# A hybrid decoder block: the retention output norm rewritten, PSUM banks reassigned, the mixer's stages reordered

## The chip, the cores and the metric

The kernel runs on the 8 cores of one Trainium2 chip. Each core computes one of the 8 batch entries, with no exchange between cores. The metric is the device time of the slowest core in microseconds; less is better.

## The reference

One layer of a decoder block on x (8, 4096, 1024), float32. Cut to what matters here:

```python
h = h + 0.5 * swiglu(rmsnorm(h, ffn1_norm), w1, w3, w2)          # D_FF = 2816
proj = rmsnorm(h, mix_norm) @ w_in                               # 1024 -> 2560
u_pool, q, k, v, g = split(proj)                                 # 512 columns each
a = pool_mixer(u_pool, pool_w, pool_scale)                       # windows 2, 4, 8, 16
b = retention(q, k, v, g, ret_norm)
h = h + concat([a, b]) @ w_out
h = h + 0.5 * swiglu(rmsnorm(h, ffn2_norm), ...)
return rmsnorm(h, final_norm)

# in retention, per chunk of 128 tokens and per head of 128 channels:
o = o_intra + o_cross
o = o * rsqrt(mean(o * o, axis=-1) + EPS)      # the output norm, per head
return silu(g) * (o * gain)
```

## The kernel before

Each core works through 4096 tokens in 8 tiles of 512. A tile is 4 token blocks of 128 (`tt`), which are also the 4 chunks of the retention (`c`). For each tile the phases are: feed-forward A (`ffn_phase_a`, L404: 352 matmuls at L414), feed-forward B (L427, matmuls at L434) with the norm (`norm_tt`, L373) and the transposes to `xnT` (`tr_tt`, L388) of each block, the mixer (L443), then the same two feed-forward phases with the second set of weights, and the final norm (L676). Weights are converted to bf16 once at the start, into a scratch area in DRAM, and streamed from there through a ring of 16 slots by DMAs on SyncE's queue (`issue_load`, L338).

The order of the work is written by hand. A small tracker (`Sched`, L53) appends each operation to the list of its engine, and each engine runs its list in order. A `Buf` stands for a tile or a PSUM bank as a whole: an operation that writes it waits for the last writer and for all readers since, whatever part of the tile each touches. Two TensorE operations never wait for each other.

There are 8 PSUM banks of 128x512 float32 (`psum[0..7]`, `ps` in the profile). The mixer's steps, by engine:

- `proj(c)` (L471): 80 matmuls into banks 0 to 4. ScalarE copies out `up_tok`, q, k, `v_tok` and the gate (L505, from bank 4). GpSimd (POOL) applies the rotary embedding to q and multiplies the gate by its gain into `sgb`, VectorE (DVE) applies the rotary embedding to k, with scratch in `rB[:,1,:]`.
- `stage_a(c)` (L511): 8 transposes into bank 5, copied to `qkT` by VectorE (L521); 4 matmuls into bank 6, and the running state R on VectorE (L528 to L532).
- `stage_b(c)` (L535): the scores in bank c % 2 and the mask on VectorE, into `PT` (L544).
- `stage_c(c)` (L549): 8 matmuls (L554, L558) into bank 2 or 3, then the output norm: four Squares with accumulator on ScalarE (L563, each followed by an accumulator read), one Sqrt (L567), a reciprocal (L570) and four products on VectorE (L573), into `btok`. The Squares' own output goes to `junk`, which the tracker doesn't follow.
- `stage_d(c)` (L579): 4 transposes of `btok` into one half of bank 5, copied by ScalarE into `mixT` (L587).
- `pool1(g)` (L592): 8 matmuls with band matrices for each of 4 groups, into bank 7 or 4, copied by ScalarE (L608). `pool2(g)` (L611): one matmul into bank 6 or 7, copied with a scale by ScalarE (L616).
- `wout_tt(tt)` (L620): 32 matmuls of the output projection for a block (L626) into banks 4, 5 or 6, 7, and two additions into h on VectorE (L633).

The calls at L638 to L674 set the order. `norm_tt` is a Square and a Sqrt on ScalarE, a reciprocal and a product on VectorE (L383, into `xnb`). `tr_tt(tt)` uses bank tt % 2; ScalarE copies for even tt (L398), VectorE for odd tt (L401).

Of the kernel before, what the change touches and what calls it, by code (L numbers as in the profile page):

```python
# [15 lines left out]
NTT = 4  # L16
# [141 lines left out]
def build_nc(ntiles=S // T):  # L158
# [27 lines left out]
    with es:  # L186
# [38 lines left out]
        btok = sb("btok", [128, 2, 512], BF)  # L225
        ossq = sb("ossq", [128, 2, 4], F32)
        ort = sb("ort", [128, 2, 4], F32)
        orinv = sb("orinv", [128, 2, 4], F32)
# [47 lines left out]
        B_btok = [Buf(), Buf()]  # L276
        B_ossq = [[Buf() for _ in range(4)] for _ in range(2)]
        B_ort = [Buf(), Buf()]
        B_orinv = [Buf(), Buf()]
# [108 lines left out]
        def tr_tt(tt):  # L388
            bank = tt % 2
# [53 lines left out]
        def mixer(ti, hb, tr3_pending):  # L443
# [105 lines left out]
            def stage_c(c):  # L549
                n = gn[c]  # L550
                bank = 2 + c % 2
# [265 lines left out]
```

How the kernel before makes its waits and increments, by code:

```python
    def emit(self, eng, h):  # L134
        waited = {}
        for o in self.ops[eng]:
            need = {}
            for d in o.deps:
                k = d.sem.num
                if waited.get(k, 0) >= d.val:
                    continue
                if k not in need or need[k][1] < d.val:
                    need[k] = (d.sem, d.val)
            for k, (sem, val) in need.items():
                h.wait_ge(sem, val)
                waited[k] = val
            if o.fn is None:
                continue
            r = o.fn(h)
            if o.ndma:
                assert len(r) == o.ndma
                for ins in r:
                    ins.then_inc(o.sem, 16)
            elif o.needed:
                r.then_inc(o.sem, 1)
```

## Time and profile before

| | us |
|---|---|
| median of 3 runs | 2981.05 |
| lowest and highest run | 2975.43, 3345.24 |
| the profiled execution | 2968.33 |
| its span on the slowest core | 2966.6 |
| spans of the 8 cores | 2958.2 to 2966.6 |
| TensorE busy in the span | 2478.8 (84%) |
| VectorE, ScalarE, GpSimd busy | 876.8, 750.7, 266.2 |

The profile shows one execution on the slowest core. PE is TensorE's matmuls, PEld its weight loads, DVE VectorE, ACT ScalarE, POOL GpSimd. A row of a timeline gives a start and a length in us, the line of the kernel, what is written and read, and how often the instruction repeats; in brackets stands how long the engine was idle before it and what ended that. A start is counted from the start of the span. The last of the 8 mixers runs from about 2735 to 2832 us.

### The profile page before, as it was taken

How to read it: one execution, taken by the hardware profiler on the slowest of the kernel's cores; microseconds unless marked ns; L12 is line 12 of the kernel's file. 1: busy time of each engine (PE TensorE's matmuls, PEld its weight loads, DVE VectorE, ACT ScalarE, POOL GpSimd, SP SyncE). 2: the span in 40 equal slices, each digit the busy share in tenths (PEclk: the TensorE clock that was granted, in tenths of full speed). 3: DMA queues.
4: the chain of work that ended last, by engine and by line, in shares of the span. 5: the costliest groups of instructions: out<-in, count | busy, mean ns of one | idle time of the engine just before them, and what ended most of it. 6: DMA issues, size and time to landing. Idle time of an engine off the chain costs nothing.

```text
span 2966.6 us, 39207 instructions; the slowest of 8 cores (2958.2 to 2966.6 us)
## 1 busy us (share of the span) xinstructions
PE 2478.8 (84%) x14044; PEld 1341.5 (45%) x14044; DVE 876.8 (30%) x1329; ACT 750.7 (25%) x1577; POOL 266.2 (9%) x289
## 2 busy tenths in 40 slices
PE   2743537999799987999799987999799997999797
PEld 1211334444644464444644464444644464444643
DVE  1100223222523243222523243222523244222522
ACT  1000213222422133222422133222422133222421
POOL 2100140000200030000300030000300030000300
PEclk9876767999899997999899997999899997999899
DMA  9999999674244643374244632364244633464341
GB/s 162 172 162 163 158 130 177 160 248 132 79 143 147 203 128 99 123 240 132 87 142 142 210 124 97 128 235 133 91 141 133 220 115 102 132 206 122 99 136 42
DMA packets 176461, 429.96 MB, mean 145 GB/s; under 512 B 13328, under 2 KB 76944, under 8 KB 176272
## 3 DMA queue, kind: packets, MB, share of 16 engines
q1 hardware_dynamic: 104928, 368.17, 39.6%
q0 software_dynamic: 71344, 59.28, 15.4%
q8 instruction: 117, 1.92, 0.3%
q14 instruction: 72, 0.59, 0.1%
HBM read 453.12 MB, written 58.72 MB: 173 GB/s over the span
## 4 chain that ended last, share of the span: by engine, by line
PE 71%; issue 15%; DVE 6%; ACT 4%; POOL 2%; DMA 1%; DVEq 0%; ACTq 0%; SPq 0%; POOLq 0%
PE ps L414 39%; PE ps L434 18%; PE ps L479 7%; PE ps L626 3%; POOL scr L329 2%; PE ps L392 1%; DMA gain_cur<-gains 1%; ACT xnb L375 1%; ACT rB L563 1%; DVE btok L573 1%; DVE h L633 1%; DVE xnb L383 1%; ACT actT L496 1%; DVE rB L460 1%; DVE xnT L401 1%
## 5 line engine op out<-in xcount | busy, mean ns | idle before, releaser
L414 PE MATMUL ps<-xnT,ring 128*128 128x512 bf16 x5632 | 1258.5, 387 | 75.1 <-DMA ring<-scr 67.6
L414 PEld LDWEIGHTS ps<-xnT,ring 128*128 128x128 bf16 x5632 | 558.2, 99 | 772.2 <-issue 134.5
L434 PE MATMUL ps<-ring,actT 128*128 128x512 bf16 x2816 | 623.7, 382 | 56.8 <-DMA ring<-scr 56.8
L421 DVE TENSOR_TENSOR actT<-silu,ps 128x512 bf16<-128x512 f32 x352 | 241.4, 688 | 1050.1 <-PE ps L414 1015.1
L419 ACT ACTIVATE silu<-ps 128x512 f32<-128x512 f32 x352 | 210.3, 597 | 1018.2 <-PE ps L414 1018.0
L434 PEld LDWEIGHTS ps<-ring,actT 128*128 128x128 bf16 x2816 | 274.5, 98 | 390.3 <-issue 69.7
L479 PE MATMUL ps<-ring,xnT 128*128 128x256 bf16 x2560 | 304.3, 282 | 27.5 <-DVE xnT L401 15.9
L479 PEld LDWEIGHTS ps<-ring,xnT 128*128 128x128 bf16 x2560 | 257.0, 101 | 69.1 <-issue 31.5
L375 ACT ACTIVATE xnb<-h 128x1024 bf16<-128x1024 f32 x96 | 101.0, 1052 | 475.5 <-DVE h L438 355.2
L438 DVE SCALAR_TENSOR_TENSOR h<-ps,h 128x512 f32<-128x512 f32 x128 | 88.4, 691 | 415.5 <-PE ps L434 414.6
L392 PE MATMUL ps<-ident,xnb 128*128 128x128 bf16 x832 | 69.9, 235 | 132.3 <-DVE xnb L383 71.5
L383 DVE SCALAR_TENSOR_TENSOR xnb<-h,rstd,gain_cur 128x1024 bf16<-128x1024 f32 x96 | 123.3, 1284 | 71.3 <-DMA gain_cur<-gains 60.4
L370 POOL DMA_DIRECT2D y<-h x8 | 6.5, 816 | 1410.0 <-DVE actT L421 706.8
L626 PE MATMUL ps<-ring,actT 128*128 128x256 bf16 x1024 | 132.6, 293 | 0.3
L392 PEld LDWEIGHTS ps<-ident,xnb 128*128 128x128 bf16 x832 | 57.2, 105 | 151.6 <-issue 142.8
L626 PEld LDWEIGHTS ps<-ring,actT 128*128 128x128 bf16 x1024 | 105.9, 105 | 22.0 <-issue 3.9
L458 POOL TENSOR_TENSOR rB<-actT,rope 128x256 f32<-128x256 f32 x32 | 23.5, 736 | 916.1 <-ACT actT L489 916.1
L398 ACT ACTIVATE xnT<-ps 128x1024 bf16<-128x1024 bf16 x56 | 56.7, 1013 | 109.0 <-PE ps L392 109.0
L583 PE MATMUL ps<-ident,btok 128*128 128x128 bf16 x128 | 19.1, 303 | 68.3 <-DVE btok L573 68.3
L517 PE MATMUL ps<-ident,qrot 128*128 128x128 bf16 x128 | 12.7, 224 | 73.3 <-POOL qrot L467 62.6
L680 ACT ACTIVATE rB<-h 128x1024 bf16<-128x1024 f32 x32 | 33.6, 1051 | 138.0 <-DVE h L438 74.6
L458 DVE TENSOR_TENSOR rB<-actT,rope 128x256 f32<-128x256 f32 x32 | 14.6, 455 | 162.4 <-ACT actT L496 162.4
(78 smaller groups left out, 1337.9 us busy)
## 6 DMA issues: line engine op xcount, KB each, us to landing
ring<-scr SPq DMA_DIRECT2D x640, 512.0 KB, 8.1
h<-x SPq DMA_DIRECT2D x8, 2048.0 KB, 10.5
y<-h POOLq DMA_DIRECT2D x8, 2048.0 KB, 15.4
gain_cur<-gains SPq DMA_DIRECT2D x24, 512.0 KB, 7.1
scr<-w1a POOLq DMA_DIRECT2D x11, 512.0 KB, 80.8
scr<-w3a POOLq DMA_DIRECT2D x11, 512.0 KB, 92.6
scr<-w2a POOLq DMA_DIRECT2D x11, 512.0 KB, 127.9
scr<-w1b POOLq DMA_DIRECT2D x11, 512.0 KB, 87.9
```

What stands on the lines that cost most here:

```text
L329: return [e.dma_start(out=dst, in_=src)]
L375: sc.op("act", lambda e: e.activation(out=xnb[:, tt, :], in_=h[:, tt, :], func=AF.Square, accum_out=ssq[:, tt:tt + 1]), reads=[B_h[hb][tt] ...
L383: sc.op("dve", lambda e: e.scalar_tensor_tensor(out=xnb[:, tt, :], in0=h[:, tt, :], scalar=rstd[:, tt:tt + 1], in1=gain_cur[:], op0=ALU.mu ...
L392: sc.op("pe", lambda e, kc=kc: e.transpose(out=pbf[:, kc * 128:(kc + 1) * 128], in_=xnb[:, tt, kc * 128:(kc + 1) * 128], identity=ident[:] ...
L398: sc.op("act", lambda e: e.activation(out=dst, in_=src, func=AF.Copy), reads=[B_P[bank]], writes=[B_xnT[tt]])
L414: sc.op("pe", lambda e, wv=wv, kc=kc, j=j, pbk=pbk: e.matmul(out=psum[pbk][:], lhsT=wv[:, kc, j * 128:(j + 1) * 128], rhs=xnT[:, kc, :], s ...
L419: sc.op("act", lambda e, pa=pa, st=st: e.activation(out=silu_t[st][:], in_=psum[pa][:], func=AF.Silu), reads=[B_P[pa]], writes=[B_silu[st]])
L421: sc.op("dve", lambda e, pb=pb, st=st, f=f: e.tensor_tensor(out=actT[:, f, :], in0=silu_t[st][:], in1=psum[pb][:], op=ALU.mult), reads=[B_ ...
L434: sc.op("pe", lambda e, wv=wv, f=f, dh=dh, bank=bank: e.matmul(out=psum[bank][:], lhsT=actT[:, f, tt * 128:(tt + 1) * 128], rhs=wv[:, f % ...
L438: sc.op("dve", lambda e, dh=dh, bank=bank: e.scalar_tensor_tensor(out=h[:, tt, dh * 512:(dh + 1) * 512], in0=psum[bank][:], scalar=0.5, in ...
L479: sc.op("pe", lambda e, wv=wv, kc=kc, bi=bi, half=half: e.matmul(out=psum[bi][:, half * 256:(half + 1) * 256], lhsT=xnT[:, kc, c * 128:(c ...
L626: sc.op("pe", lambda e, wv=wv, j=j, cg=cg, bank=bank: e.matmul(out=psum[bank][:, (cg % 2) * 256:(cg % 2 + 1) * 256], lhsT=mixT[:, j, tt * ...
```

## The change

The output norm of `stage_c` is rewritten. `stage_c` gets four banks (2, 3, 6, 7), `pool1` gets banks 4 and 5, `pool2` banks 0 and 1, and `wout_tt` banks 2, 3 and 6, 7. `btok` and the small statistics get one copy per chunk. All of `stage_c` comes ahead of `pool2`, and all of `stage_d` behind it. In the output projection the transposes of a block come later, each into a bank of its own. No DMA is added or moved against the matmuls that read its slot.

```diff
-        btok = sb("btok", [128, 2, 512], BF)
+        btok = sb("btok", [128, 4, 512], BF)
...
-        def tr_tt(tt):
-            bank = tt % 2
+        def tr_tt(tt, bank=None):
+            if bank is None:
+                bank = tt % 2
...
             def stage_c(c):
                 n = gn[c]
-                bank = 2 + c % 2
+                bank = (2, 3, 6, 7)[c]
...
-                for hh in range(H):
-                    sc.op("act", lambda e, hh=hh: e.activation(
-                        out=junk[:, hh * 128:(hh + 1) * 128], in_=psum[bank][:, hh * 128:(hh + 1) * 128],
-                        func=AF.Square, accum_out=ossq[:, p2, hh:hh + 1]),
-                        reads=[B_P[bank]], writes=[B_ossq[p2][hh]])
-                sc.op("act", lambda e: e.activation(out=ort[:, p2, :], in_=ossq[:, p2, :], func=AF.Sqrt, bias=eps_t[:],
+                osq = rB[:, 1, :]
+                sc.op("act", lambda e: e.activation(out=osq, in_=psum[bank][:], func=AF.Square),
+                      reads=[B_P[bank]], writes=[B_rB[1]])
+                sc.op("dve", lambda e: e.tensor_reduce(
+                    out=ossq[:, c, :], in_=osq.rearrange("p (h e) -> p h e", h=H), axis=mybir.AxisListType.X,
+                    op=ALU.add),
+                    reads=[B_rB[1]], writes=[B_ossq[c]])
+                sc.op("act", lambda e: e.activation(out=ort[:, c, :], in_=ossq[:, c, :], func=AF.Sqrt, bias=eps_t[:],
                                                     scale=1.0 / 128),
...
-                for hh in range(H):
-                    sc.op("dve", lambda e, hh=hh: e.scalar_tensor_tensor(
-                        out=btok[:, p2, hh * 128:(hh + 1) * 128], in0=psum[bank][:, hh * 128:(hh + 1) * 128],
-                        scalar=orinv[:, p2, hh:hh + 1], in1=sgb[:, c, hh * 128:(hh + 1) * 128],
-                        op0=ALU.mult, op1=ALU.mult),
-                        reads=[B_P[bank], B_orinv[p2], B_sgb[c]], writes=[B_btok[p2]])
+                sc.op("dve", lambda e: e.reciprocal(out=orinv[:, c, :], in_=ort[:, c, :]),
+                      reads=[B_ort[c]], writes=[B_orinv[c]])
+                sc.op("dve", lambda e: e.tensor_tensor(
+                    out=osq.rearrange("p (h e) -> p h e", h=H), in0=psum[bank][:].rearrange("p (h e) -> p h e", h=H),
+                    in1=orinv[:, c, :].unsqueeze(2).broadcast_to([128, H, 128]), op=ALU.mult),
+                    reads=[B_P[bank], B_orinv[c]], writes=[B_rB[1]])
+                sc.op("pool", lambda e: e.tensor_tensor(out=btok[:, c, :], in0=osq, in1=sgb[:, c, :], op=ALU.mult),
+                      reads=[B_rB[1], B_sgb[c]], writes=[B_btok[c]])
...
             def pool1(g):
-                bank = 7 if g % 2 == 0 else 4
+                bank = 4 + g % 2
...
             def pool2(g):
-                bank2 = 6 + (g % 2)
+                bank2 = g % 2
...
             def wout_tt(tt):
+                wb = (2, 3) if tt % 2 == 0 else (6, 7)
                 for cg in range(4):
-                    bank = 4 + (tt % 2) * 2 + cg // 2
+                    bank = wb[cg // 2]
...
             stage_c(0)
             stage_b(2)
             stage_c(1)
-            stage_d(0)
             stage_b(3)
             stage_c(2)
-            stage_d(1)
+            stage_c(3)
             for g in range(4):
                 pool2(g)
-            stage_c(3)
+            stage_d(0)
+            stage_d(1)
             stage_d(2)
             stage_d(3)
-            for tt in range(NTT):
-                wout_tt(tt)
-                norm_tt(hb, tt)
-                if tt >= 1:
-                    tr_tt(tt - 1)
+            wout_tt(0)
+            norm_tt(hb, 0)
+            wout_tt(1)
+            norm_tt(hb, 1)
+            wout_tt(2)
+            norm_tt(hb, 2)
+            tr_tt(0, bank=0)
+            wout_tt(3)
+            norm_tt(hb, 3)
             for _ in range(4):
                 issue_load()
-            tr_tt(3)
+            tr_tt(1, bank=1)
+            tr_tt(2, bank=4)
+            tr_tt(3, bank=5)
```

The lines of the changed kernel lie up to ten higher than those of before (L563 is L564, L608 is L611, L616 is L619, L587 is L590, L626 is L630).

ScalarE's list in the first tile's mixer, from pool1's second copy to the copies of stage d; `ps` with its number is the bank read, `ort` the Sqrt's output. Before:

```order
L608 ACTIVATE actT<-ps4 128x512 [waits sem_pe]
L563 ACTIVATE rB,ossq<-ps2 128x128 [waits sem_pe]
L563 ACTIVATE rB,ossq<-ps2 128x128 x3
L567 ACTIVATE ort<-ossq,eps_t 128x4 [waits sem_act]
L563 ACTIVATE rB,ossq<-ps3 128x128 [waits sem_pe]
L563 ACTIVATE rB,ossq<-ps3 128x128 x3
L567 ACTIVATE ort<-ossq,eps_t 128x4 [waits sem_act]
L587 ACTIVATE actT<-ps5 128x4x128 [waits sem_pe]
L563 ACTIVATE rB,ossq<-ps2 128x128 [waits sem_pe]
```

and in the changed kernel:

```order
L611 ACTIVATE actT<-ps5 128x512 [waits sem_pe]
L564 ACTIVATE rB<-ps2 128x512 [waits sem_pe,sem_dve]
L570 ACTIVATE ort<-ossq,eps_t 128x4 [waits sem_dve]
L564 ACTIVATE rB<-ps3 128x512 [waits sem_pe,sem_dve,sem_pool]
L570 ACTIVATE ort<-ossq,eps_t 128x4 [waits sem_dve]
L564 ACTIVATE rB<-ps6 128x512 [waits sem_pe,sem_dve,sem_pool]
L570 ACTIVATE ort<-ossq,eps_t 128x4 [waits sem_dve]
L564 ACTIVATE rB<-ps7 128x512 [waits sem_pe,sem_dve,sem_pool]
L570 ACTIVATE ort<-ossq,eps_t 128x4 [waits sem_dve]
L619 ACTIVATE actT<-ps0,pscale_t 128x512 [waits sem_pe]
```

Four Squares per chunk have become one; from the second chunk on it waits for GpSimd too. Pool1's second copy reads bank 5 instead of 4. The copies of stage d have moved behind all of these.

TensorE's list at the end of the same mixer: the transposes of stage d (`btok`), the output projection (`ring,actT`) and the transposes of the normed blocks (`xnb`), to the next phase's first matmuls. Before:

```order
L583 MATMUL ps<-ident,btok 128x128 x8
L626 MATMUL ps<-ring,actT 128x256 x64
L392 MATMUL ps<-ident,xnb 128x128 x8
L626 MATMUL ps<-ring,actT 128x256 x32
L392 MATMUL ps<-ident,xnb 128x128 x8
L626 MATMUL ps<-ring,actT 128x256 x32
L392 MATMUL ps<-ident,xnb 128x128 x16
L414 MATMUL ps<-xnT,ring 128x512 x352
```

and in the changed kernel:

```order
L616 MATMUL ps<-actT,poolw_t 128x512 x4
L586 MATMUL ps<-ident,btok 128x128 x16
L630 MATMUL ps<-ring,actT 128x256 x96
L393 MATMUL ps<-ident,xnb 128x128 x8
L630 MATMUL ps<-ring,actT 128x256 x32
L393 MATMUL ps<-ident,xnb 128x128 x24
L415 MATMUL ps<-xnT,ring 128x512 x352
```

All 16 transposes of `btok` stand together now, behind pool2 (L616); three blocks of the output projection run without transposes between them, and three blocks' transposes come at the end.

## Rows read from the trace of the kernel before

**Rows 1.** The page's chain that ended last, shares by engine

```profile
PE 71%; issue 15%; DVE 6%; ACT 4%; POOL 2%; DMA 1%; DVEq 0%; ACTq 0%; SPq 0%; POOLq 0%
```

**Rows 2.** TensorE's waits, 640 to 2966 us: total us, times, longest us

```profile
PE ps L583 <- DVE btok L573: 59.8, 21, 4.2
PE ps L392 <- DVE xnb L383: 46.9, 28, 4.6
```

**Rows 3.** Timeline of TensorE, last tile: start us, us, engine, line, op [idle, releaser]

```profile
2783.17 0.38 PE L517 MATMUL ps<-ident,qrot 128*128 128x128 bf16 x4 [1.32 <-DVE qkT L521]
...
2783.99 0.61 PE L539 MATMUL ps<-qkT 128*128 128x128 bf16 x8
...
2799.22 1.16 PE L613 MATMUL ps<-actT,poolw_t 128*128 128x512 bf16 x2 [0.64 <-ACT actT L616]
...
2805.34 0.58 PE L583 MATMUL ps<-ident,btok 128*128 128x128 bf16 x4 [3.68 <-DVE btok L573]
2805.72 9.38 PE L626 MATMUL ps<-ring,actT 128*128 128x256 bf16 x64
...
2816.42 3.66 PE L626 MATMUL ps<-ring,actT 128*128 128x256 bf16 x32
```

**Rows 4.** Timeline of VectorE, last tile, same columns

```profile
2782.35 0.68 DVE L521 COPY qkT<-ps 128x1024 bf16<-128x1024 bf16 x1
...
2784.86 0.68 DVE L521 COPY qkT<-ps 128x1024 bf16<-128x1024 bf16 x1
...
2792.24 0.18 DVE L570 RECIPROCAL orinv<-ort 128x4 f32<-128x4 f32 x1 [3.57 <-ACT ort L567]
2792.60 1.72 DVE L573 SCALAR_TENSOR_TENSOR btok<-ps,orinv,sgb 128x128 bf16<-128x128 f32 x4 [0.18 <-DVE orinv L570]
```

**Rows 5.** Timeline of ScalarE, last tile, same columns

```profile
2789.33 0.28 ACT L563 ACTIVATE rB<-ps 128x128 bf16<-128x128 f32 x1 [6.78 <-PE ps L558]
...
2790.55 1.28 ACT L567 ACT_TABLE_LOAD   x1
2791.84 0.30 ACT L567 ACTIVATE ort<-ossq,eps_t 128x4 f32<-128x4 f32 x1
...
2798.40 1.26 ACT L616 ACTIVATE actT<-ps,pscale_t 128x512 bf16<-128x512 f32 x2
2799.91 1.27 ACT L616 ACTIVATE actT<-ps,pscale_t 128x512 bf16<-128x512 f32 x2 [0.25 <-PE ps L613]
...
2802.63 0.30 ACT L567 ACTIVATE ort<-ossq,eps_t 128x4 f32<-128x4 f32 x1
...
2806.08 0.60 ACT L587 ACTIVATE actT<-ps 128x512 bf16<-128x512 bf16 x1 [2.49 <-PE ps L583]
```

**Rows 6.** Single lines, all 8 tiles: duration ns min/median/max

```profile
L507 POOL TENSOR_TENSOR sgb<-sg,retg_b x32: 1262/1447/1718, 415.1 to 2780.7; 128x512 bf16<-128x512 f32 x32
...
L544 DVE TENSOR_TENSOR PT<-ps,mask_t x32: 678/679/690, 445.5 to 2796.8; 128x512 bf16<-128x512 f32 x32
...
L532 DVE CAST Rbf<-R x32: 427/427/1306, 418.7 to 2787.0; 128x512 bf16<-128x512 f32 x32
...
L505 ACT ACTIVATE sg<-ps x32: 597/597/598, 344.9 to 2779.0; 128x512 f32<-128x512 f32 x32
```

**Rows 7.** Timeline of VectorE, output projection of the last tile

```profile
2815.74 1.48 DVE L633 TENSOR_TENSOR h<-ps,h 128x512 f32<-128x512 f32 x2
...
2820.42 1.48 DVE L633 TENSOR_TENSOR h<-ps,h 128x512 f32<-128x512 f32 x2
...
2825.10 0.68 DVE L401 COPY xnT<-ps 128x1024 bf16<-128x1024 bf16 x1
```

**Rows 8.** TensorE after idle; then a window: length, busy of each engine, PEclk, DMA

```profile
2734.99 1.01 PE L392 MATMUL ps<-ident,xnb 128*128 128x128 bf16 x8 [3.11 <-ACT xnT L398]
...
2752.85 7.15 PE L479 MATMUL ps<-ring,xnT 128*128 128x256 bf16 x64 [2.27 <-DVE xnT L401]
...
2788.20:2805.70 17.50, 8.40 (x60) 6.14 (x61) 7.89 (x23) 11.04 (x44) 0.00 (x0) 0.50 0.21 60
```

More of the change, by code:

```diff
@@ L224, in build_nc @@
         Rbf = sb("Rbf", [128, 5, 512], BF)
-        btok = sb("btok", [128, 2, 512], BF)
-        ossq = sb("ossq", [128, 2, 4], F32)
-        ort = sb("ort", [128, 2, 4], F32)
-        orinv = sb("orinv", [128, 2, 4], F32)
+        btok = sb("btok", [128, 4, 512], BF)
+        ossq = sb("ossq", [128, 4, 4], F32)
+        ort = sb("ort", [128, 4, 4], F32)
+        orinv = sb("orinv", [128, 4, 4], F32)
         junk = rB[:].rearrange("p a b -> p (a b)").bitcast(BF)[:, 0:D]
@@ L275, in build_nc @@
         B_Rbf = [Buf() for _ in range(5)]
[L276 to L279, printed above, removed]
+        B_btok = [Buf() for _ in range(4)]
+        B_ossq = [Buf() for _ in range(4)]
+        B_ort = [Buf() for _ in range(4)]
+        B_orinv = [Buf() for _ in range(4)]
         Bq32 = [B_act[12 + 0], B_act[12 + 1]], [B_act[12 + 2], B_act[12 + 3]]
@@ L561, in stage_c @@
                         reads=[B_qkT[c], B_Rbf[n % 5]], writes=[B_P[bank]])
-                for hh in range(H):
-                    sc.op("act", lambda e, hh=hh: e.activation(
-                        out=junk[:, hh * 128:(hh + 1) * 128], in_=psum[bank][:, hh * 128:(hh + 1) * 128],
-                        func=AF.Square, accum_out=ossq[:, p2, hh:hh + 1]),
-                        reads=[B_P[bank]], writes=[B_ossq[p2][hh]])
-                sc.op("act", lambda e: e.activation(out=ort[:, p2, :], in_=ossq[:, p2, :], func=AF.Sqrt, bias=eps_t[:],
-                                                    scale=1.0 / 128),
-                      reads=B_ossq[p2] + [B_eps], writes=[B_ort[p2]])
@@ L570, in stage_c @@
-                sc.op("dve", lambda e: e.reciprocal(out=orinv[:, p2, :], in_=ort[:, p2, :]),
-                      reads=[B_ort[p2]], writes=[B_orinv[p2]])
-                for hh in range(H):
-                    sc.op("dve", lambda e, hh=hh: e.scalar_tensor_tensor(
-                        out=btok[:, p2, hh * 128:(hh + 1) * 128], in0=psum[bank][:, hh * 128:(hh + 1) * 128],
-                        scalar=orinv[:, p2, hh:hh + 1], in1=sgb[:, c, hh * 128:(hh + 1) * 128],
-                        op0=ALU.mult, op1=ALU.mult),
-                        reads=[B_P[bank], B_orinv[p2], B_sgb[c]], writes=[B_btok[p2]])
+                osq = rB[:, 1, :]
@@ new lines, in stage_c @@
+                sc.op("act", lambda e: e.activation(out=osq, in_=psum[bank][:], func=AF.Square),
[5 more added lines that the diff above has]
+                sc.op("act", lambda e: e.activation(out=ort[:, c, :], in_=ossq[:, c, :], func=AF.Sqrt, bias=eps_t[:],
+                                                    scale=1.0 / 128),
+                      reads=[B_ossq[c], B_eps], writes=[B_ort[c]])
@@ L584, in stage_d @@
                         out=pbf[:, p2 * 512 + hh * 128: p2 * 512 + (hh + 1) * 128],
-                        in_=btok[:, p2, hh * 128:(hh + 1) * 128], identity=ident[:]),
-                        reads=[B_btok[p2], B_cbf], writes=[B_P[5]])
+                        in_=btok[:, c, hh * 128:(hh + 1) * 128], identity=ident[:]),
+                        reads=[B_btok[c], B_cbf], writes=[B_P[5]])
                 sc.op("act", lambda e: e.activation(
@@ L631, in wout_tt @@
                 for dh in range(2):
-                    bank = 4 + (tt % 2) * 2 + dh
+                    bank = wb[dh]
                     sc.op("dve", lambda e, dh=dh, bank=bank: e.tensor_tensor(
```

## The prediction

> **What bounds the kernel now.** I read the page's chain of work first [rows 1]: TensorE carries 71% of it, so its work in the feed-forward stages is the time, and a change to the mixer counts only where TensorE stands still. TensorE's waits after the start-up [rows 2] show where: over seven tiles it waits 59.8 us for `btok` (8.5 per tile) and 46.9 us for `xnb` (6.7 per tile); no DMA is among its waits there. Then I read the timelines of the last tile, engine by engine [rows 3 to 5, 7]; the other tiles repeat them to 0.1 us. From 2783 to 2805.7 the three engines run a relay: nearly every step waits for one on another engine. The retention stretch has TensorE at a granted clock of 0.50 [rows 8], busy 8.4 of 17.5 us. So not the busy time of ScalarE or VectorE bounds this stretch (11.0 and 7.9 us of 17.5 there), but the length of the chain of dependent steps. From 2805.7 on the output projection runs, then the norm of each token block. I count what the change does to that chain, in one tile, then times eight.
>
> **Part A, the banks of pool1.** Before, pool1 used banks 7 and 4, both free. Now groups 1 and 3 use bank 5, which holds the transposes of chunk 2 until VectorE has copied them: L521 ends at 2782.35 + 0.68 = 2783.03 [rows 4]. So group 1 starts at 2783.17, where the transposes of chunk 3 start now (the same release, 0.14 later) [rows 3]. Then come, on the same bank: group 1's eight matmuls (0.61, as L539 x8), release of ScalarE 0.10, its copy 0.60, back to TensorE 0.14, group 3's matmuls 0.61, 0.10 + 0.60 + 0.14 again, then chunk 3's eight transposes, 0.61, and 0.10 to VectorE: 2786.8. Before, VectorE took that copy at 2784.86, as soon as it was free [rows 4]. VectorE waits behind it with the whole state update and both masks, so all of the retention moves by **1.9 us**. That is with TensorE at full clock. An idle stretch of 2.27 us left it there, after one of 3.11 us it ran x8 in 1.01 us instead of 0.61 [rows 8]; the new idle stretch is about 3 us. At half clock three steps grow by 0.4: 3.1 us. I take the middle, **2.5 us**. Group 0's bank 4 must wait for L505, which ended beside it; that costs some tenths which the longer wait behind it hides.
>
> **Part B, the output norm.** Removed per chunk: four Squares with accumulator reads on ScalarE, four products on VectorE (1.72 us) [rows 4]. Added: one Square over 128x512, a reduction and a 128x512 product on VectorE, a 128x512 product on GpSimd. All of these pass through one scratch tile, `rB[:,1,:]`: the Square of chunk c+1 writes it and so waits until GpSimd's product of chunk c has read it (the order shows that wait on sem_pool). Before, the squares of different chunks shared only an untracked junk area. So four chunks now run strictly one after the other. One period:
> release to ScalarE 0.15, Square 0.60 (as L505 [rows 6]), to VectorE 0.10 [rows 4, 5], reduction 0.68, to ScalarE 0.10, Sqrt 0.30, to VectorE 0.10, reciprocal and its own wait 0.36 (2792.24 to 2792.60 [rows 4]), product 0.68 (as L544), to GpSimd 0.15, product 1.26: **4.48 us**. The two steps at GpSimd are taken as 0.15, since the other releases in these rows lie between 0.10 and 0.15.
> The reduction is not in the trace. Its bounds are the nearest VectorE rows over 512 elements: 0.43 (L532, a cast) and 0.68 (L544) [rows 6]; I take 0.68, the row whose operation also does arithmetic. The Trainium skill ("VectorE: DVE Perf Modes", section "The perf-mode tier table") says that the reduction has only the single-rate mode, while copies of fp32 may run at twice that: by that rule it is 0.68, and a sum with 0.43 would be 8 us lower in all. GpSimd's product: L507, of the same size, has a shortest of 1.26 and a median of 1.45 [rows 6], the latter while VectorE works on SBUF tiles; here VectorE runs at most a mask from PSUM beside it, so 1.26. The Trainium skill ("SBUF — State Buffer", section "SBUF: two separate sides") has GpSimd blocked by a VectorE operation in a two-port mode or with two SBUF inputs; the mask has one, so by that rule 1.26; at 1.45 the sum would be 5 us higher.
> From the first Square to the end of the fourth Sqrt it was 2789.33 to 2802.93, 13.6 us [rows 5]. Now the first chunk takes 0.60 + 0.10 + 0.68 + 0.10 + 1.28 (the table load, which still stands ahead of the first Sqrt) + 0.30 = 3.06, then three periods, 13.44: 16.5 us. **+2.9 us**; with a reduction of 0.43 it is +1.9, with GpSimd at 1.45 it is +3.5.
>
> **Part C, pool2 and the transposes behind stage c.** Before, stage d of chunks 0 to 2 and all of pool2 lay in the waits of the retention. Now all of them stand behind the fourth stage c. On ScalarE the four copies of pool2 follow the fourth Sqrt (which ends at S), two by two as now: a pair 1.26, TensorE's second pair starts 0.82 after the first copy, and from first copy to the end of the fourth it was 2798.40 to 2801.2, 2.8 us [rows 3, 5]. That is about what the last GpSimd product needs (S + 2.6), so pool2 alone is hidden. But then stage d runs four times on bank 5, and the tracker lets no transpose of the next chunk start before ScalarE has copied the last: 0.74 from transpose to copy (2805.34 to 2806.08), 0.60 copy, 0.14 back. Chunk 0's copy ends at S + 3.2, chunk 1's transposes start at S + 3.3, and with 1.48 each chunk 3's start at S + 6.25. Before, they started at S + 2.4 (2802.93 to 2805.34) [rows 3, 5]. **+3.8 us.** What follows them, 0.38 later, is the output projection, unchanged in length: 9.38 us for two blocks' worth [rows 3], part of it at half clock, as now.
>
> **Part D, the tail.** The transposes of `xnb` no longer stand between the output projections, and the waits of 0.6 to 0.9 us ahead of three of them go. It looks like 2 us. But VectorE sets the pace: its additions start at 2815.74 and 2820.42, every 4.68 us, since the next pair stands behind `xnb` of the block before [rows 7], while TensorE needs 3.66 us for a block [rows 3]. TensorE will be early and wait longer ahead of the last transposes (6 us instead of 4.6). Only the copy L401 ahead of the last additions (2825.10 to 2825.70) leaves that chain: **-0.6 us**. If instead TensorE set the pace, it would be -2.9; -0.6 by these rows.
>
> **Sum.** 2.5 + 2.9 + 3.8 - 0.6 = 8.6 us per tile. Tile 0 has the same waits (it too waits for no DMA after its retention), so times eight: **+69 us**. Ends: 1.9 + 1.9 + 3.8 - 0.6 = 7.0 (56 us) and 3.1 + 3.5 + 3.8 - 0.6 = 9.8 (78 us). The profiled execution took 2968.3 (span 2966.6 and 1.7 around it) and would take 3037. The lowest of the runs is 2975.4, the median 2981.1; from their middle, 2978, I get **3047 us**, +2.3%.
>
> **Rivals.**
> 1. Not slower by over 2%: the short chain. Place: the relay of part B and the wait of part A. If the reduction costs what the cast does (0.43) and TensorE keeps its full clock through the new wait, the sum is 7.0 per tile, +56 us, 3034: within 2%. It decides at 7.4 us per tile (59.5 us). For it: TensorE kept the clock after 2.27 us of idleness. Against: the arithmetic of L544 over 512 elements takes 0.68.
> 2. Not slower at all: occupancy. If ScalarE's and VectorE's busy time bounded the retention, one Square for four (0.60 for 1.1) and 1.4 for 1.9 us on VectorE per chunk would give -2 us per tile, with part D -2.6, so -21 us, 2957. Against it: both engines idle more than a third of that stretch, and the wait for GpSimd is in the order. It would need the scratch tile's wait to be short, under 1 us per chunk.
> 3. The tail gains in full (-2.9 instead of -0.6): 6.3 per tile, +50 us, 3028. Against: the 4.68 us.
> 4. A longer relay: half clock in part A, GpSimd at 1.45 or more: 9.8 per tile and over, +78 to +88 us, 3056 to 3066. For it: most rows of L507 are at 1.45.
>
> **How the numbers follow.** Forecast 0.52, rival 1 0.20, rival 2 0.02, rival 3 0.05, rival 4 0.21. About 2% (60 us) is what a measurement of this kernel can tell from no change. Rivals 1 and 3 are within it; of the forecast's own spread nearly all lies above. So slower 0.73, same 0.26, faster 0.01. The range goes from rival 3 down to a little below (3022), since several small errors may add up, and up to 3068.
>
> **What would show it.** In the profile after: TensorE waiting in pool1's second group for VectorE's copy of chunk 2, about 3 us, and VectorE waiting some 2 us for chunk 3's transposes; the four Squares 4.5 us apart, each released by GpSimd; four stage-d copies about 1.5 us apart and TensorE waiting for ScalarE before each; additions in the tail still 4.7 us apart, one long wait of 6 us ahead of the last transposes; TensorE's feed-forward stretches as long as before. Squares less than 3.6 us apart would prove part B wrong; transposes of stage d back to back would prove part C wrong; additions 4.1 us apart, part D.

## The result, and the profile after

The changed kernel takes 3043.25 us (median of 8 runs, 3040.4 to 3051.1). Against the kernel before in the same comparison the ratio is 1.0217, 95% interval 1.0201 to 1.0233: slower. Executions in which the cores of one die ran long at a lower granted clock (four of the 8 of the kernel before, whose plain median is therefore 3007.21) are left out of this ratio and of all those below, and where too few others were left, no ratio is given. The ratio is worth about 65 us. The profiled execution took 3042.67 us, against 2968.33 before, which was quicker than any of those 8: +74.3 us. I had forecast +69. The total agrees better than the steps do, so the steps come first.

The page of the changed kernel: its span, and the chain that ended last.

```profile
span 3041.1 us, 39000 instructions; the slowest of 8 cores (3028.7 to 3041.1 us)
...
PE 69%; issue 15%; DVE 7%; ACT 5%; POOL 3%; DVEq 0%; DMA 0%; ACTq 0%; POOLq 0%; SPq 0%
```

GpSimd's share of the chain has gone from 2 to 3%, VectorE's from 6 to 7% and ScalarE's from 4 to 5% [rows 1]: the relay of short steps has grown, not TensorE's work. TensorE's waits after the start-up (us in total, times, longest):

```profile
PE ps L555 <- DVE PT L545: 62.1, 21, 3.5
PE ps L393 <- DVE xnb L383: 45.2, 14, 4.1
PE ps L616 <- ACT actT L619: 38.7, 7, 5.5
...
PE ps L601 <- DVE qkT L522: 20.1, 7, 2.9
PE ps L586 <- ACT actT L590: 19.5, 21, 1.0
```

The wait for `btok` [rows 2] is gone, but only by name. In its place stand the wait of stage c for the mask (62.1; it was 25.3), of pool2 for ScalarE (38.7; it was 4.7), of pool1 for the copy out of bank 5 (20.1) and of stage d for ScalarE's copies (19.5). The last mixer on TensorE, from pool1's second group to the next phase:

```profile
2849.04 0.22 PE L601 MATMUL ps<-bands,up_tok 128*128 128x128 bf16 x1 [2.87 <-DVE qkT L522]
...
2851.93 0.58 PE L518 MATMUL ps<-ident,qrot 128*128 128x128 bf16 x4 [0.84 <-ACT actT L611]
...
2874.08 1.16 PE L616 MATMUL ps<-actT,poolw_t 128*128 128x512 bf16 x2 [5.53 <-ACT actT L619]
...
2876.67 0.58 PE L586 MATMUL ps<-ident,btok 128*128 128x128 bf16 x4 [1.00 <-ACT actT L590]
...
2879.63 0.58 PE L586 MATMUL ps<-ident,btok 128*128 128x128 bf16 x4 [0.90 <-ACT actT L590]
2880.01 13.24 PE L630 MATMUL ps<-ring,actT 128*128 128x256 bf16 x96
...
2904.70 1.01 PE L393 MATMUL ps<-ident,xnb 128*128 128x128 bf16 x8 [4.08 <-DVE xnb L383]
```

Pool1 waits 2.87 us where it did not wait; chunk 3's transposes run at half clock (x4 in 0.58) where they ran in 0.38 [rows 3]. Pool2's second pair waits 5.53 us; stage d then goes one chunk per 1.48 us, each waiting for ScalarE's copy. Ahead of the last transposes TensorE waits 4.08 us, and 2.38 us ahead of the ones before them; I had named one wait of 6. ScalarE beside it:

```profile
2857.57 0.60 ACT L564 ACTIVATE rB<-ps 128x512 f32<-128x512 f32 x1 [5.79 <-PE ps L559]
...
2863.09 0.60 ACT L564 ACTIVATE rB<-ps 128x512 f32<-128x512 f32 x1 [2.47 <-POOL btok L579]
...
2867.34 0.60 ACT L564 ACTIVATE rB<-ps 128x512 f32<-128x512 f32 x1 [2.47 <-POOL btok L579]
...
2871.58 0.60 ACT L564 ACTIVATE rB<-ps 128x512 f32<-128x512 f32 x1 [2.46 <-POOL btok L579]
2873.07 0.30 ACT L570 ACTIVATE ort<-ossq,eps_t 128x4 f32<-128x4 f32 x1 [0.88 <-DVE ossq L566]
```

Every Square from the second on was released by GpSimd (L579). The second starts 5.52 us after the first, as the table load lies between; the third and the fourth 4.25 us after the one before. From the first Square to the end of the fourth Sqrt it is 15.8 us (13.6 before [rows 5]), and from there to the last transposes 6.26 us (2873.37 to 2879.63; 2.4 before). The new operations, single lines (ns min/median/max):

```profile
L566 DVE TENSOR_REDUCE ossq<-rB x32: 685/686/686, 444.9 to 2872.3; 128x4 f32<-128x512 f32 x32
```

```profile
L579 POOL TENSOR_TENSOR btok<-rB,sgb x32: 1151/1154/1162, 448.5 to 2874.6; 128x512 bf16<-128x512 f32 x32
```

The tail on VectorE: additions still 4.68 us apart, as before [rows 7].

```profile
2890.41 1.48 DVE L637 TENSOR_TENSOR h<-ps,h 128x512 f32<-128x512 f32 x2
...
2895.09 1.48 DVE L637 TENSOR_TENSOR h<-ps,h 128x512 f32<-128x512 f32 x2
```

And the place that I had not looked at, the projection. TensorE, then a window over the projections of chunks 0 and 1 (length, busy of TensorE, weight loads, VectorE, ScalarE, GpSimd, then granted clock, DMA share, GB/s), first after, then the same stretch before:

```profile
2799.07 0.61 PE L393 MATMUL ps<-ident,xnb 128*128 128x128 bf16 x8 [3.11 <-ACT xnT L399]
2801.00 11.61 PE L480 MATMUL ps<-ring,xnT 128*128 128x256 bf16 x80 [1.32 <-ACT xnT L399]
...
2817.28 8.58 PE L480 MATMUL ps<-ring,xnT 128*128 128x256 bf16 x64 [2.49 <-DVE xnT L402]
```

```profile
2801.00:2825.90 24.90, 22.41 (x172) 18.25 (x173) 7.32 (x8) 9.74 (x22) 9.07 (x9) 0.82 0.41 145
```

```profile
2737.30:2760.10 22.80, 20.51 (x173) 17.34 (x174) 7.25 (x8) 9.64 (x22) 8.64 (x9) 0.90 0.43 154
```

The same 160 projection matmuls, with a granted clock of 0.82 over 24.9 us against 0.90 over 22.8. The 64 matmuls behind the wait take 8.58 us instead of 7.15 [rows 8], which is full clock.

But the changed kernel does not always do this. One tile earlier, on the same core, behind the same three waits:

```profile
2455.18 1.01 PE L393 MATMUL ps<-ident,xnb 128*128 128x128 bf16 x8 [3.11 <-ACT xnT L399]
2457.52 10.99 PE L480 MATMUL ps<-ring,xnT 128*128 128x256 bf16 x80 [1.32 <-ACT xnT L399]
...
2473.19 7.15 PE L480 MATMUL ps<-ring,xnT 128*128 128x256 bf16 x64 [2.49 <-DVE xnT L402]
```

Here the projection takes 41.6 us, as in the kernel before. I counted the projections of tiles 2 to 8 on all eight cores, 56 for each kernel. Before, all take 40.8 to 42.0 us. After, 28 are short (41.0 to 42.2 us) and 28 long (43.6 to 43.8). Behind a short one it takes 11.3 us from pool1 to stage c, behind a long one 10.6 (medians), so part of the difference comes back. The slowest core, which sets the time, has six long projections of seven; cores 2 and 7 have one each.

I read the starts of these stretches on TensorE in all tiles of the slowest core. Medians over tiles 2 to 8, in us; the last row is the median of the seven intervals from one projection's start to the next:

| stretch | before | after | |
|---|---|---|---|
| end of feed-forward B to the projection | 5.9 | 5.5 | -0.4 |
| projection, four chunks | 41.4 | 43.7 | +2.3 |
| projection to pool1, pool1 to stage c | 0.5 + 8.9 | 0.9 + 10.85 | +2.3 |
| stage c to the output projection | 17.6 | 23.6 | +6.0 |
| output projection to feed-forward A | 26.75 | 26.65 | -0.1 |
| feed-forward A | 78.3 | 78.8 | +0.5 |
| tile to tile | 334.6 | 344.75 | +10.2 |

The rows add up to 10.6; the feed-forward phases between are some 0.4 shorter. Over the eight cores the median tile is 344.2 us (before: 334.4).

The first tile is not like the others. The second projection starts 2.0 us later than before (4.5 by the medians of the cores), not some 10, since the first tile's start-up, in which the projection takes 102.9 us (105.2 before), 61.3 of them one wait (62.6 before), differs from core to core by 5 to 8 us. From there to the end it is 72.5 us more. Together this makes the +74.

### The profile page after: what moved, and what is told of

Same layout as the page of the kernel before. It is cut to its first block, busy times and chain, and to the rows that moved or that the text cites. A ratio compares the mean times of both kernels' runs of the same rounds, so it can differ in the third digit from the quotient of the medians.

```text
span 3041.1 us, 39000 instructions; the slowest of 8 cores (3028.7 to 3041.1 us)
## 1 busy us (share of the span) xinstructions
PE 2506.5 (82%) x14044; PEld 1357.3 (45%) x14044; DVE 879.7 (29%) x1265; ACT 737.1 (24%) x1353; POOL 301.9 (10%) x321
## 4 chain that ended last, share of the span: by engine, by line
PE 69%; issue 15%; DVE 7%; ACT 5%; POOL 3%; DVEq 0%; DMA 0%; ACTq 0%; POOLq 0%; SPq 0%
PE ps L415 38%; PE ps L435 18%; PE ps L480 7%; PE ps L630 3%; POOL scr L329 2%; ACT xnb L375 1%; DVE h L637 1%; PE ps L393 1%; POOL btok L579 1%; DVE ossq L566 1%; ACT actT L497 1%; ACT rB L564 1%; DVE rB L461 1%; DVE actT L463 1%; DVE rB L575 1%
## 5 line engine op out<-in xcount | busy, mean ns | idle before, releaser
L480 PE MATMUL ps<-ring,xnT 128*128 128x256 bf16 x2560 | 316.5, 289 | 28.4 <-DVE xnT L402 17.4
L480 PEld LDWEIGHTS ps<-ring,xnT 128*128 128x128 bf16 x2560 | 263.4, 104 | 75.4 <-issue 31.8
L630 PE MATMUL ps<-ring,actT 128*128 128x256 bf16 x1024 | 134.9, 298 | 0.3
L630 PEld LDWEIGHTS ps<-ring,actT 128*128 128x128 bf16 x1024 | 108.2, 107 | 23.8 <-issue 3.9
L459 POOL TENSOR_TENSOR rB<-actT,rope 128x256 f32<-128x256 f32 x32 | 23.6, 737 | 926.2 <-ACT actT L490 926.2
L555 PE MATMUL ps<-v_tok,PT 128*128 128x128 bf16 x128 | 29.4, 304 | 70.8 <-DVE PT L545 70.8
L459 DVE TENSOR_TENSOR rB<-actT,rope 128x256 f32<-128x256 f32 x32 | 22.4, 699 | 171.4 <-ACT actT L497 92.2
L637 DVE TENSOR_TENSOR h<-ps,h 128x512 f32<-128x512 f32 x64 | 44.1, 689 | 93.0 <-PE ps L630 90.5
L518 PE MATMUL ps<-ident,qrot 128*128 128x128 bf16 x128 | 14.0, 239 | 68.0 <-POOL qrot L468 61.3
```

Of the source, the lines that this page charges most:

```text
L480: sc.op("pe", lambda e, wv=wv, kc=kc, bi=bi, half=half: e.matmul(out=psum[bi][:, half * 256:(half + 1) * 256], lhsT=xnT[:, kc, c * 128:(c ...
L630: sc.op("pe", lambda e, wv=wv, j=j, cg=cg, bank=bank: e.matmul(out=psum[bank][:, (cg % 2) * 256:(cg % 2 + 1) * 256], lhsT=mixT[:, j, tt * ...
L637: sc.op("dve", lambda e, dh=dh, bank=bank: e.tensor_tensor(out=h[:, tt, dh * 512:(dh + 1) * 512], in0=psum[bank][:], in1=h[:, tt, dh * 512 ...
```

## The experiments

"A tile" below is this tile-to-tile median of the profiled execution; the ratio is from the timed runs, against the kernel before.

**1. Pool1 back on its banks.** The changed kernel with

```diff
-                bank = 4 + g % 2
+                bank = 7 if g % 2 == 0 else 4
```

> The changed kernel with pool1 back on banks 7 and 4 alone. Theory (bank 5 makes pool1 wait for VectorE's copy): in the changed kernel's last tile VectorE stands idle 2.23 us ahead of the copy of chunk 3, since TensorE waited 2.87 us in pool1. Without it that copy follows at once, the first stage-c matmul comes 1.9 us sooner after pool1's first, so 15 to 19 us less in all: ratio to before about 1.016. Rival (the wait is hidden behind the longer relay that follows): under 5 us less, ratio 1.020 to 1.022.

Measured: a tile 341.6 instead of 344.75; pool1 to stage c 8.9 again. Ratio 1.014, interval 1.007 to 1.021; too wide to decide by itself, but the profile (3.1 us per tile) is on the theory's side: 2.3 at the place, and 0.8 in the tail and the next phase, where the matmuls behind the wait ran faster (96 of the output projection in 12.72 us instead of 13.24).

**2. Two scratch tiles.** The changed kernel with

```diff
-                osq = rB[:, 1, :]
+                osq = rB[:, c % 2, :]
```

and the same index in the tracked buffer.

> The changed kernel with the norm's scratch alternating between rB[:,0,:] and rB[:,1,:], nothing else. Theory (one scratch tile makes the four chunks' norms strictly serial, 4.25 us from Square to Square): the Square of chunk c+1 no longer waits for GpSimd's product of chunk c, and VectorE's own list sets the pace: reduction 0.69, to Sqrt and back 0.50, reciprocal 0.28, product 0.60, mask 0.60, so 2.7 us per chunk from reduction to reduction. Three periods save 4.7 us per tile, about 37 us: ratio about 1.009. Rival (the pace is set by the engines' releases anyway, VectorE's list being in order): under 1 us per chunk saved, ratio 1.014 or more.

Measured: ratio 1.0065 (1.0033 to 1.0098), a tile 337.9. ScalarE:

```profile
2818.17 0.60 ACT L564 ACTIVATE rB<-ps 128x512 f32<-128x512 f32 x1 [5.39 <-PE ps L559]
...
2821.13 0.58 ACT L564 ACTIVATE rB<-ps 128x512 f32<-128x512 f32 x1
...
2824.21 0.60 ACT L564 ACTIVATE rB<-ps 128x512 f32<-128x512 f32 x1 [0.33 <-PE ps L559]
...
2828.34 0.30 ACT L570 ACTIVATE ort<-ossq,eps_t 128x4 f32<-128x4 f32 x1 [0.88 <-DVE ossq L566]
```

The Squares start about 3 us apart and no longer wait for GpSimd; the second starts right behind the table load. From the first to the end of the fourth Sqrt it is 10.5 us instead of 15.8. The shared scratch tile alone cost 5.3 us per tile there. The projection, too, is shorter (41.95 us), though nothing was changed there.

**3. Four banks for stage d.** The changed kernel with

```diff
-                pbf = psum[5][:].bitcast(BF)
+                db = (4, 5, 0, 1)[c]
+                pbf = psum[db][:].bitcast(BF)
```

> The changed kernel with stage d's four chunks in banks 4, 5, 0 and 1 instead of all in bank 5. Theory (bank 5 tracked as a whole makes transposes and copies alternate, 1.48 us per chunk, 6.26 us from the fourth Sqrt to the last transposes): the transposes stand ready, the four copies follow each other 0.5 to 0.6 us apart behind pool2's, and the output projection starts some 3 us sooner per tile, 24 us in all: ratio about 1.014. Rival (the copies on ScalarE, four of pool2 and four of stage d, are the limit by themselves): under 1 us per tile, ratio 1.019 or more.

Measured: ratio 1.0098 (1.0052 to 1.0143), a tile 341.2. TensorE:

```profile
2847.22 1.91 PE L587 MATMUL ps<-ident,btok 128*128 128x128 bf16 x16
2848.93 1.06 PE L631 MATMUL ps<-ring,actT 128*128 128x256 bf16 x4
2850.91 9.33 PE L631 MATMUL ps<-ring,actT 128*128 128x256 bf16 x84 [0.92 <-ACT actT L591]
```

All 16 transposes run in one piece, and stage c to the output projection takes 20.3 us instead of 23.6. As four matmuls of the output projection run ahead, and it then waits 0.92 us for the copies, some 2.4 of these 3.3 us are gained; I had expected 3. This tile time is the slowest core's, some of whose projections take 42.2 and 43.7 us; on five of the eight cores all projections of tiles 2 to 8 take 41.2 to 41.5 and a tile 337.9 to 338.1.

**4. The norm alone.** The kernel before with only the new `stage_c` norm, on its two buffers.

> The kernel before with only the output norm rewritten (one Square, reduction, product, GpSimd's product, scratch rB[:,1,:]), its banks, buffers and order as they were. Theory (the serial norm costs by itself): Square to Square 4.25 us where it was 3.6 us on average, the last Sqrt comes 2.2 us later, and the last transposes another 0.6 us later, as GpSimd's product stands in place of VectorE's four: about +2.8 us per tile, +22 us: ratio 1.006 to 1.009. Rival (the norm alone would be a gain, the new order spoils it): ratio 1.000 or below. TensorE's waits for stage d in between may add 1 us per tile, since stage b and c of later chunks stand behind them.

Measured: ratio 1.0042, interval 0.9984 to 1.0099, which decides nothing; a tile 337.9, +3.3, of it +3.5 between stage c and the output projection (21.1). The Squares of chunks 1 and 2 again wait for GpSimd (4.24 us apart). By the profile the norm alone costs 3.5 us there, more than the 2.8 that I expected.

**5. The order alone.** The kernel before with four banks for stage c, pool2 and all of stage d behind it, and the copies of `btok` and the statistics that this needs.

> The kernel before with only stage c's four banks, pool2 and all of stage d behind the fourth stage c, and the buffers this needs; norm, pool1 and tail as before. Theory (the new order has two sides): chunks 2 and 3 no longer stand behind stage d and pool2, so the fourth Sqrt ends about 2.7 us sooner; but the last transposes come 6.25 us behind it instead of 2.4. Together +1.1 us per tile, +9 us, ratio 1.002 to 1.004. Rival (the order alone costs the 3.8 us per tile that I forecast for it): ratio 1.009 to 1.011.

Measured: ratio 1.0006 (0.9995 to 1.0017), no difference. ScalarE, the first Square, the fourth Sqrt and the last copy:

```profile
2805.01 0.28 ACT L563 ACTIVATE rB<-ps 128x128 bf16<-128x128 f32 x1 [6.79 <-PE ps L558]
...
2815.78 0.30 ACT L567 ACTIVATE ort<-ossq,eps_t 128x4 f32<-128x4 f32 x1
...
2823.35 0.60 ACT L587 ACTIVATE actT<-ps 128x512 bf16<-128x512 bf16 x1 [0.88 <-PE ps L583]
```

The fourth Sqrt ends 11.1 us after the first Square instead of 13.6, and the last copy of stage d starts 7.3 us behind that Sqrt instead of 3.2. Stage c to the output projection is 18.8 (+1.2; in the tile shown 19.1), and 0.7 comes back behind it and 0.4 in feed-forward A, where TensorE's clock was higher (the first 64 matmuls of the output projection in 8.56 us instead of 9.38). So a tile takes 334.5, as before: most of the order's cost is met by its own gain when the norm is not serial, and the rest came back in the clock. That is less than the 1.002 to 1.004 that I expected.

**6. The tail alone.** The kernel before with `wout_tt` on banks 2, 3 and 6, 7 and the later transposes.

> The kernel before with only the output projection's banks (2, 3 and 6, 7) and the later transposes of xnb. Theory (VectorE's and ScalarE's chain of additions and norm, 4.68 us per block, sets this stretch): only the one copy leaves the chain, 0.6 us less per tile, and up to 0.5 us of it goes back to a colder clock in the next phase: 0 to 5 us less, ratio 0.998 to 1.000. Rival (TensorE sets it): 2.9 us less per tile, 23 us, ratio 0.992.

Measured: ratio 0.9994 (0.9983 to 1.0005). The stretch is 26.1 us instead of 26.75: the 0.6 us of one copy. Feed-forward A behind it takes 0.3 more, so the tile gains next to nothing. TensorE does not set this stretch.

**7. and 8. TensorE kept busy around the projection.** Both kernels with extra matmuls whose results nobody reads; `warm(5, 14)` writes 14 of them into bank 5:

```diff
+            warm(5, 14)
             tr_tt(2)
+            warm(5, 5)
             mixer(ti, hb, True)
...
+                    if bi == 0 and c == 1:
+                        warm(5, 10)
```

Before:

> The kernel before with idle TensorE time filled around the projection: 14 extra matmuls into bank 5 ahead of the second transposes of block 2, 5 behind them, 10 in proj(1) ahead of its second bank; their results are not used. Theory (the projection is slow only since TensorE's clock falls in the idle stretches ahead of it): the 80 matmuls of proj(0) take 8.9 us instead of 11.0, 2 to 2.5 us less per tile, ratio 0.993 to 0.995. Rival (the extra matmuls cost what they give, or the projection waits for data): ratio 1.000 or more.

Changed:

> The changed kernel with the same extra matmuls around the projection, results not used. Theory (the projection's 2.3 us per tile that the changed kernel loses beside the forecast steps are the clock alone): proj(0) 8.9 us instead of 11.6, the 64 matmuls of proj(1) 7.15 instead of 8.58, about 4 us less per tile, 33 us in all, so ratio about 1.011, and the projection as long as in the kernel before with the same matmuls. Rival (VectorE and GpSimd collide in the rotary embedding, and the projection waits for them): the 64 matmuls start as late as before and at most 2 us per tile are gained, ratio 1.016 or more.

Measured: the projection takes 39.3 us in the kernel before (41.4 without) and 39.5 in the changed one (43.7 without). In the changed kernel:

```profile
2787.20 3.19 PE L407 MATMUL ps<-bands,ident 128*128 128x512 bf16 x14
...
2792.39 8.89 PE L486 MATMUL ps<-ring,xnT 128*128 128x256 bf16 x80 [0.24 <-ACT xnT L399]
...
2805.96 7.15 PE L486 MATMUL ps<-ring,xnT 128*128 128x256 bf16 x64 [0.32 <-DVE xnT L402]
```

80 matmuls in 8.89 us, 64 in 7.15: full clock in both, and 39.5 on all eight cores. So of the projection's 2.3 us all but 0.2 are TensorE's clock; the 0.2 are the longer wait for VectorE's copy (2.49 us instead of 2.27). A tile of the kernel before takes 331.1 us with these matmuls, 3.5 less. But the changed kernel's tile gains 3.4 us, not the 4.2 of the projection: pool1 to stage c now takes 11.6 instead of 10.85, as it does behind the short projections above. The timed ratio (1.023, interval 1.0165 to 1.0295; I had expected 1.011) doesn't show the gain that the profile shows (span 3028.6 against 3041.1), and the kernel before with these matmuls (span 2958.7) has no ratio. The mechanism is shown in the profiles, its worth in the timed runs is not.

**9. No doubled transposes.** The waits ahead of the projection led me to something that both kernels have. The loop over blocks ends with `tr_tt(2)`, and L717 calls `tr_tt(2)` again, into the same bank 0 that ScalarE must first copy.

```diff
                 if tt >= 1:
-                    tr_tt(tt - 1)
+                    tr_tt(tt - 1, bank=(0, 1, 5)[tt - 1])
             for _ in range(NG):
                 issue_load()
-            tr_tt(2)
             mixer(ti, hb, True)
```

> The kernel before without the second, identical transposes of block 2 ahead of the mixer, and with block 2's transposes in bank 5 instead of 0. Theory: TensorE no longer waits 3.11 us for ScalarE's copy out of bank 0 and 1.32 us for the second copy, nor runs the 8 transposes twice; the projection starts 5.4 us sooner, at full clock (8.9 instead of 11.0 us). But proj(1) waits for block 3's norm, which ends when it ended: the gain is limited to what is late next there. The transposes of block 3 came 11 us after the first projection matmul; block 3's norm was ready 3 us before the first, so that is no limit. 6 to 7 us less per tile, about 50 us in all: ratio 0.982 to 0.985. Rival (the wait moves to proj(1)): 1 to 2 us per tile, ratio 0.995 to 0.997.

Measured on the kernel before: 2933.22 us, ratio 0.9833 (0.9814 to 0.9853), a tile 327.7, 6.9 less. The changed kernel was not run without the doubled transposes. TensorE:

```profile
2703.21 0.61 PE L393 MATMUL ps<-ident,xnb 128*128 128x128 bf16 x8
2703.66 8.90 PE L480 MATMUL ps<-ring,xnT 128*128 128x256 bf16 x80
...
2717.01 8.81 PE L480 MATMUL ps<-ring,xnT 128*128 128x256 bf16 x64 [2.27 <-DVE xnT L402]
```

The projection follows without a gap, at full clock (8.90 for 80). Proj(1) still waits 2.27 us, and the clock falls behind that wait (64 in 8.81).

**10. to 12. A shorter relay.** Three steps upon each other. First, in the kernel before, block 3's transposes inside proj(0), copied by ScalarE, and the changed kernel's tail:

> The kernel before without the doubled transposes, with block 3's transposes inside proj(0) (ahead of its third bank, in bank 5, copied by ScalarE), and with the changed kernel's tail. Theory: beside the 7 us per tile of the kernel without the doubled transposes, proj(1) no longer waits 2.27 us for VectorE's copy, and its 64 matmuls take 7.15 instead of 8.8; the tail gives 0.6. About 11 us per tile, 88 us, ratio 0.970 to 0.972. Rival (ScalarE's copy inside proj(0) delays the copies of q and k, and proj(1) waits for its banks): ratio 0.978 or more.

Then the relay, with the changed kernel as the base, the first step's edits in it and pool1 back on banks 7 and 4. `norm_c` holds what follows the Sqrt (reciprocal, one VectorE product into one of three scratch tiles, GpSimd's product):

```diff
-            stage_a(3)
...
-            stage_c(3)
             for g in range(4):
                 pool2(g)
...
+            sc.op("act", lambda e: e.activation(out=ort[:, 0, 0:1], in_=eps_t[:], func=AF.Sqrt, bias=eps_t[:],
+                                                scale=1.0),
+                  reads=[B_eps], writes=[B_ort[0]])
+            stage_a(3)
+            for c in range(4):
+                stage_b(c)
+            for c in range(4):
+                stage_c(c)
+            for c in range(4):
+                norm_c(c)
+            for c in range(4):
+                stage_d(c)
```

> The same, with the retention's relay shortened: pool2 right behind pool1, a Sqrt on a constant there so that the table is loaded early, four score banks and four mask tiles so that all stage b run at once, four banks for stage c and for stage d, the Squares as before, the norm's product in one VectorE instruction and GpSimd's product, with three scratch tiles. Theory (the length of the relay is what counts, and each release, wait on a shared tile and table load in it can be taken away by itself): from the first stage-c matmul to the output projection about 11 us instead of 17.6, ScalarE's Squares (1.4 us per chunk) setting the pace. 6 to 7 us less per tile than the kernel beside it, 50 us: ratio 0.952 to 0.956. Rival (the relay is bounded by VectorE's and ScalarE's work): ratio 0.965 or more.

Then extra matmuls in the idle stretches:

> The same, with extra matmuls whose results are not used: 6 around the first stages d and 18 ahead of the last block's transposes, where TensorE would stand idle. Theory (the clock after these idle stretches is worth 2 us in the output projection and 2 us in the next phase): 2 to 4 us less per tile, 16 to 32 us: ratio 0.943 to 0.950. Rival (the extra matmuls delay the transposes as much as the clock gives): within 0.3% of the kernel beside it.

Measured:

| | tile | stage c to output projection | ratio | interval |
|---|---|---|---|---|
| start and tail | 324.2 | 17.5 | none | none (profiled execution 2918.68 us) |
| short relay | 319.15 | 12.2 | 0.9619 | 0.9596 to 0.9643 |
| and busy | 316.8 | 12.0 | 0.9568 | 0.9545 to 0.9592 |

The first has its projection in 36.9 us, with no wait in it, as expected. The second lost 17.5 - 12.2 = 5.3 us of relay, not 6 to 7. Both timed ratios lie above what I expected (0.952 to 0.956 and 0.943 to 0.950). ScalarE in the second:

```profile
2688.54 1.28 ACT L664 ACT_TABLE_LOAD   x1
...
2692.59 0.28 ACT L568 ACTIVATE rB<-ps 128x128 bf16<-128x128 f32 x1 [2.47 <-PE ps L563]
...
2693.05 0.28 ACT L568 ACTIVATE rB<-ps 128x128 bf16<-128x128 f32 x1
...
2694.63 0.26 ACT L568 ACTIVATE rB<-ps 128x128 bf16<-128x128 f32 x1
```

The table load (L664) is out of the relay. But the four Squares of a chunk start 0.46 us apart, where they were 0.25 apart in experiment 5 (2.04 us from chunk to chunk): I had put the four sums of a chunk under one tracked buffer, and by the tracker's rule each Square then waits for the one before, where each sum had a buffer of its own in experiment 5. That is the fault of the change under study, in small; I did not run the kernel without it. The third: feed-forward A takes 76.0 us instead of 78.4, and the transposes ahead of it run at full clock (x8 in 0.61 us instead of 1.01). The output projection did not gain its 2 us (96 matmuls in 12.49 us, 12.41 without the extra ones). 0.9568 is the best version that I ran; 4.3% less than the kernel before.

## Why the prediction was right and where it was wrong

- **Part A** forecast +2.5 us per tile, measured +2.3 (0.4 ahead of pool1, which I had thought hidden, and 1.9 behind). The full-clock end of my range (1.9) holds for pool1 in the tiles with a long projection; the clock fell only by chunk 3's transposes. Behind a short projection it is mostly 2.3 to 2.8, with the 0.4 ahead near the half-clock end of 3.1. Undone, 3.1 us come back.
- **Part B** forecast +2.9, measured +2.2. The mechanism is shown by experiment 2. The size: the period is 4.25, not 4.48, as GpSimd's product takes 1.15 (below the 1.26 that I took from L507), its two releases about 0.07 less than my 0.30, and VectorE's product follows the reciprocal 0.07 sooner than the one before did. The reduction takes 0.686 us, as L544 and not as the cast. The Trainium skill ("VectorE: DVE Perf Modes", section "The perf-mode tier table") gives a reduction the single-rate mode only; this trace agrees.
- **Part C** forecast +3.8, measured +3.85, inside the changed kernel. Experiment 5 shows that this is no property of the order: alone the new order costs 1.2 in that stretch, because it also brings the fourth Sqrt forward by 2.5 us. I had called it the price of the order; it is the price of the order together with the serial norm, which gives nothing forward.
- **Part D** forecast -0.6; alone that is what it gives in its stretch (experiment 6). In the changed kernel the stretch gave 0.1: the additions of block 1 come 10.4 us after its start (2880.01 to 2890.41) instead of 10.0 [rows 3, 7], since TensorE is at half clock for longer there (granted 0.73 over the first 9.4 us, 0.77 before). I had taken the length of the output projection as unchanged.
- **The step that failed** is one that I left out of the sum without a reason: "TensorE's feed-forward stretches as long as before", and the projection taken as untouched. On the slowest core the projection grew by 2.3 us per tile and feed-forward A by 0.5; the other stretches between the mixers gave some 0.8 back. Experiments 7 and 8 show the projection's part to be the granted clock. Without these the parts give 8.2 us (2.3 + 2.2 + 3.85 - 0.1) against my 8.6, with them 10.2.
- **"Times eight"** failed too. Eight times 10.2 would be 82 us. The first tile added 2.0 us instead of 8.6, and the seven others 72.5 instead of 60. So the +69 came near the profile's +74 by luck: one error of 6.6 us and one of 12 with opposite signs. The timed ratio's 65 us lie 4 below the forecast.
- What stays open is why the changed kernel's clock falls now in one place and now in another. The idle stretches ahead of the projection don't decide it, for they are the same 3.11, 1.32 and 2.49 us in the long projection and in the short one. Nor does a collision of VectorE and GpSimd alone: the first rotary product on VectorE in proj(0) took 1.53 us in the long and 1.52 in the short one, against 0.42 before, and with it the third of these waits is 0.2 us longer. That wait may favour the long projection: of 56 projections each, 28 are over 43 us in the changed kernel, 21 in experiment 1 and 7 in experiment 3, where it is 2.5 us, and 0 before, 2 in experiment 2, 1 each in 5 and 6, where it is 2.3. No run changes that wait alone.
- Rivals 1 and 3 would have left it within 2%; of the short chain's two conditions the full clock through pool1's wait was met on the slowest core, the cheap reduction was not (0.686); the tail's full gain failed on the 4.68 us. The interval (1.0201 to 1.0233) leaves "slower by over 2%" standing, barely.

The parts don't add up: part A undone is worth 3.1 us per tile, the norm alone 3.3, the order alone 0, and the tail alone -0.6 in its stretch, 5.8 together of the 10.2. The rest is the norm and the order upon each other (+1.3 in the relay: 23.6 against 17.6 + 3.5 + 1.2) and, as far as is known, the clock.

## What to carry to other kernels

Fewer and wider instructions shortened nothing here, where engines hand work to each other and mostly wait. In such a stretch, count the steps of the chain and ask of each shared tile, accumulator and PSUM bank whether its tracking makes the next round wait for this one. A scratch tile that nobody reads later still needs as many copies as rounds are to overlap. Before reordering a stretch, look for waits around it that no data needs: the doubled transposes cost the kernel before 1.7%, nearly as much as the change. And before you explain a stretch by the slowest core, look at the same stretch in other tiles and on the other cores: the longer projection came in half of them only.

## What the runs showed of the hardware

- TensorE's granted clock makes the stretches of a kernel depend on each other. Behind the same idle stretches (3.11, 1.32 and 2.49 us) one kernel on one core ran in two ways: x8 in 1.01 us, then 80 matmuls in 10.99 and 64 in 7.15; or x8 in 0.61, then 80 in 11.61 and 64 in 8.58. Filled in one place (4.2 us less in the projection), the loss came partly back in another (3.4 us less in the tile).
- GpSimd's product of a float32 and a bf16 tile (128x512) took 1.15 us in all 32 cases, with two float32 tiles at best 1.26 [rows 6].
- A VectorE operation on SBUF took 1.53 us where it started 0.02 us behind a GpSimd operation on SBUF, and 0.42 us where it started 0.09 us ahead of one.
- ScalarE's 128x128 Squares with accumulator start 0.46 us apart where the tracker makes each wait for the one before (experiment 11), and 0.25 where it doesn't (experiment 5).
